# GpSimd issues each indirect row fetch one slab later in its order, in the heads' stage

### What does this kernel compute?

```python
def peer_ffn(x, w_q, sub_keys, u, v):
    ...
        q = (xi @ w_q).reshape(n, PEER_HEADS, 2, PEER_KEY_DIM)
        s = jnp.einsum('nhpc,hpkc->nhpk', q, sub_keys).astype(jnp.float32)
        ts, ti = lax.top_k(s, PEER_TOPK)
        cand_s = (ts[:, :, 0, :, None] + ts[:, :, 1, None, :]).reshape(...)
        cand_i = (ti[:, :, 0, :, None] * PEER_NKEYS + ti[:, :, 1, None, :]).reshape(...)
        best_s, best_p = lax.top_k(cand_s, PEER_TOPK)
        idx = jnp.take_along_axis(cand_i, best_p, axis=-1)
        gate = jax.nn.softmax(best_s, axis=-1)
        act = jax.nn.gelu(jnp.einsum('nd,nhkd->nhk', xi, u[idx]).astype(jnp.float32), approximate=False)
        return jnp.einsum('nhk,nhkd->nd', (gate * act).astype(xi.dtype), v[idx])
```

### What does the change do?

GpSimd issues the fetches that stood right behind a slab's low part behind the next slab's low part. The first of them in turn 1 stands behind the second low part; the last two of each turn stand behind the first low part of the turn that follows. No instruction is added or left out.

```diff
+            def turn_fetches(h, j):
+
+                if 0 < h < PH - 1:
+                    if j == 0 and h == 1:
+                        pool.wait_ge(own_turned, 1)
+                    for k in range((h - 1) * TURN_PICKS + j * TURN_PICKS // TURN,
+                                   (h - 1) * TURN_PICKS + (j + 1) * TURN_PICKS // TURN):
+                        if j == 0 or k % TOP == 0:
+                            pool.wait_ge(head_done, k // TOP + 1)
+                        own_fetch(k)
+                elif h == PH - 1 and j >= TURN - ROWS_G:
+                    k = HEAD_PICKS + j - (TURN - ROWS_G)
+                    pool.wait_ge(head_done, k // TOP + 1)
+                    own_fetch(k)
+
             for h in range(PH + 1):
                 for j in range(TURN if h < PH else 2 * GAP):
                     n = LOW_POOL + h * TURN + j
                     cut_low_scaled(pool, n // SLOTS, slot(n))
-                    if 0 < h < PH - 1:
-                        if j == 0 and h == 1:
-                            pool.wait_ge(own_turned, 1)
-                        for k in range((h - 1) * TURN_PICKS + j * TURN_PICKS // TURN,
-                                       (h - 1) * TURN_PICKS + (j + 1) * TURN_PICKS // TURN):
-                            if j == 0 or k % TOP == 0:
-                                pool.wait_ge(head_done, k // TOP + 1)
-                            own_fetch(k)
-                    elif h == PH - 1 and j >= TURN - ROWS_G:
-                        k = HEAD_PICKS + j - (TURN - ROWS_G)
-                        pool.wait_ge(head_done, k // TOP + 1)
-                        own_fetch(k)
+                    if j:
+                        turn_fetches(h, j - 1)
+                    elif h:
+                        turn_fetches(h - 1, TURN - 1)
```

### What did one profiled run look like?

One profiled execution on the slowest core, in us unless ns is written; L12 is line 12 of the kernel. 1 busy time (PEld: TensorE's weight loads), 2 busy tenths in 40 slices (PEclk: granted clock), 3 DMA queues, 4 the chain that ended last, 5 costly groups with the idle time before them and its releaser, 6 DMA issues.

```text
span 2404.6 us, 38221 instructions
## 1 busy us (share of the span) xinstructions
PE 2322.7 (97%) x13522; PEld 1292.4 (54%) x13522; DVE 1695.5 (71%) x2994; ACT 1104.2 (46%) x1677; POOL 552.2 (23%) x418
## 2 busy tenths in 40 slices
PE   8999999999999999999999999999999999999998
PEld 4446764555555566655555555554444444443454
DVE  5327765688999989977888888877443448775235
ACT  4266433666665788853333333344422233332133
POOL 0000001667788631124222222112000010000001
PEclk9999999999999999999999999999999999999988
DMA  5200022688889669999999999914233323333321
GB/s 181 78 27 1 1 71 88 190 282 298 311 320 325 212 225 339 347 336 360 377 362 359 359 356 360 373 54 127 84 114 105 97 79 105 100 101 96 105 70 53
DMA packets 164872, 470.67 MB, mean 196 GB/s; under 512 B 17745, under 2 KB 70737, under 8 KB 163985
## 3 DMA queue, kind: packets, MB, share of 16 engines
q1 hardware_dynamic: 109312, 289.48, 35.7%
q0 software_dynamic: 36864, 134.23, 15.1%
q10 hardware_dynamic: 18576, 45.36, 5.0%
HBM read 421.56 MB, written 47.45 MB: 195 GB/s over the span
## 4 chain that ended last, share of the span: by engine, by line
PE 76%; DVE 15%; issue 3%; ACT 2%; DMA 2%; DVEq 1%; POOL 1%; SPq 0%; ACTq 0%
PE psum L552 23%; PE psum L553 22%; PE psum L554 22%; DVE arena L2115 4%; DMA arena<-in_urows,arena 1%; DVEq L2040 1%; PE psum L434 1%; PE psum L1140 1%; PE psum L1017 1%; PE psum L1141 1%; PE psum L895 1%; DVE arena L526 1%; DVE arena L1911 1%; POOL arena L532 1%; DVE arena L477 0%
## 5 line engine op out<-in xcount | busy, mean ns | idle before, releaser
L552 PE MATMUL psum<-arena 128*128 128x384 f16 (+2 forms) x3648 | 1261.8, 347 | 28.2 <-issue 8.9
L553 PE MATMUL psum<-arena 128*128 128x384 f16 (+2 forms) x3648 | 1264.2, 347 | 0.0
L554 PE MATMUL psum<-arena 128*128 128x384 f16 (+2 forms) x3648 | 1257.2, 346 | 0.0
L552 PEld LDWEIGHTS psum<-arena 128*128 128x128 f16 x3648 | 354.5, 97 | 362.5 <-issue 46.1
L554 PEld LDWEIGHTS psum<-arena 128*128 128x128 f16 x3648 | 353.7, 97 | 324.0 <-issue 6.8
L553 PEld LDWEIGHTS psum<-arena 128*128 128x128 f16 x3648 | 353.9, 97 | 310.5 <-issue 6.5
L526 DVE SCALAR_TENSOR_TENSOR arena<-arena 128x1024 f16<-128x1024 f32 x216 | 265.7, 1233 | 289.1 <-ACT arena L513 288.0
L513 ACT ACTIVATE arena<-arena 128x1024 f16<-128x1024 f32 x216 | 226.3, 1051 | 244.7 <-PE psum L554 233.3
L1670 ACT ACTIVATE arena<-arena 128x1024 f16<-128x1024 f32 x128 | 135.3, 1057 | 300.2 <-PE psum L554 278.6
L532 POOL TENSOR_TENSOR arena<-arena 128x1024 f16<-128x1024 f32 x104 | 228.6, 2198 | 95.6 <-ACT arena L521 94.1
L445 POOL TENSOR_TENSOR arena<-arena 128x512 f32<-128x512 f32 x15 | 19.8, 1319 | 901.8 <-ACT arena L399 901.8
(11 more groups left out here) (258 smaller groups left out, 2224.4 us busy)
## 6 DMA issues: line engine op xcount, KB each, us to landing
arena<-in_w SPq DMA_DIRECT2D x320, 512.0 KB
arena<-in_v SPq DMA_DIRECT2D x128, 512.0 KB
early_activations<-arena ACTq DMA_DIRECT2D x124, 192.0 KB
arena<-early_activations SPq DMA_DIRECT2D x124, 192.0 KB
gate_matrix<-arena ACTq DMA_DIRECT2D x5, 4096.0 KB, 16.5
arena<-gate_matrix SPq DMA_DIRECT2D x32, 640.0 KB
arena<-in_xT SPq DMA_DIRECT2D x4, 512.0 KB, 5.8
arena<-in_urows,arena POOLq DMA_INDIRECT x128
```

Of the source, the lines that this page charges most:

```text
L552: nc.tensor.matmul(ps, a_h, b_h, start=first, stop=False)
L553: nc.tensor.matmul(ps, a_h, b_l, start=False, stop=False)
L554: return nc.tensor.matmul(ps, a_l, b_h, start=False, stop=last)
```

### How long did it take before?

| | us |
|---|---|
| median of 3 runs | 2408.44 (2406.14 to 2415.27) |
| the profiled execution | 2406.34 |
| its span | 2404.6 |
| TensorE busy | 2322.7 (97%) |
| VectorE busy | 1695.5 (71%) |
| ScalarE busy | 1104.2 (46%) |
| GpSimd busy | 552.2 (23%) |
| TensorE waiting for L532, 4 times | 5.6 |
| GpSimd's fetches waiting for L2102, 440 to 800 us, 6 times | 36.0 |
| VectorE's L2115 waiting for fetched rows, 440 to 800 us, 12 times | 21.4 |
| ScalarE's idle time before L1580, 440 to 800 us | 22.0 over 5 turns, longest 5.5, and 7.8 once |

### What was expected?

TensorE was taken as busy nearly throughout, with VectorE keeping step in the heads' stage. VectorE's losses, 4.8 us once and about 20 over six turns, some 25, less 2.8 to spare, put 22 us on TensorE's path: 2430 us, range 2417 to 2439.

### What happened to the run time?

The kernel now needs 1.2% more time.

The change makes the kernel slower: 2441.67 us (2440.67 to 2443.93, 4 runs) against 2410.79 us (2406.14 to 2415.27, 4 runs), a ratio of 1.0122 with a 95% interval of 1.0103 to 1.0141. The direction was forecast, the size was not: 30.9 us between the medians where 22 were predicted, and the time lies 2.7 us above the top of the range.

A forecast was written before the change was run, and what follows sets the result against it.

The forecast's parts named there:

- VectorE keeps TensorE's step at the end of this stage: Heads' stage: VectorE, busy 52.31 of a late turn's 53.60 us, has under 3 us to spare before TensorE waits.
- a turn's last two rows come late: Turn boundary: last two fetches issue behind the next turn's first low part, held by ScalarE's exponential; last lands 580.3 to 581.0.
- each turn loses 3.2 to 3.9 us by it: VectorE, last dot products of each of six turns: waiting for late rows costs 3.2 to 3.9 us, about 20 us together.
- the time from a fetch's issue to its dot product: Landing time of a fetched row, taken as 5.2 to 5.9 us after issue to place the last row's arrival.
- turn 1 loses 4.8 us once: Turn 1: the fetch issued at 480.00 moves to about 484.8, behind a low part and another fetch; VectorE loses 4.8 us.
- the 5.6 us in which TensorE waited for low parts: TensorE's waits for GpSimd's low parts: the most the change can remove, gained only in waiting earlier for VectorE.

### Why the prediction had the direction and the cause right and the size wrong

The main cause of the slowdown: GpSimd works its instructions in order, and the change put the last two row fetches of each turn behind a low part that cannot start before ScalarE's exponential, which waits for VectorE itself. VectorE then stood 3.9 to 5.6 us in each of six turns in front of the rows, 27.6 us in all, and TensorE, which goes on only when VectorE's last head has ended, went on 31.9 us later. With those two fetches put back and all others left late, the kernel took 2416.34 us, ratio 1.0011 to the kernel before; with those two alone moved it took 2433.05 us, ratio 1.0083; the whole change is at 1.0122.

- That VectorE keeps TensorE's step at the end of this stage, and that its delay passes on but for under 3 us: right. VectorE's path through the stage grew by 34.5 us. VectorE's last head ended 2.8 us ahead of TensorE's first instruction behind the stage before the change and 0.2 after it, so 31.9 us arrived there.
- That a turn's last two rows come late by a wait that runs from VectorE through ScalarE and GpSimd back to VectorE: right. In the second fetching turn the low part started 2.6 us behind VectorE's differences (L2068) in both kernels (568.94 to 571.57, and 580.48 to 583.11). With the exponential moved behind ScalarE's first cut, and no fetch moved back, VectorE's last five dot products of a turn wait for no row and the kernel took 2417.15 us, where the kernel before took 2412.08.
- That each turn loses 3.2 to 3.9 us by it, about 20 us in all (six times that is 19 to 23): this is the step that failed. It measured 4.5 to 5.0 us a turn, 27.8 in all. The second fetch did issue where the forecast put it, 6.2 us behind the differences. The term that was too small is the time from a fetch's issue to its dot product, taken as 5.2 to 5.9 us. Here the last dot product of a turn started 6.1 to 7.7 us behind its fetch's issue (586.67 to 593.05 in the second turn). The trace before already held more than the forecast took: among the rows that VectorE waited for, one came 6.3 us behind its issue (538.98 to 545.27) and one 8.4 (608.23 to 616.62). Why the rows take longer in this place stays open. The fetches come just as ScalarE is let go: between 580 and 596 us three slab loads and three stores of activations were issued, and the DMA engines' busy share went from 0.00 (582 to 584 us) to 0.95 (588 to 590). But they were as full, 0.80 to 1.00 from 478 to 486 us, around the fetch of 480.00 from which the forecast took its 5.9 us. No run took the other transfers away.
- That turn 1 loses 4.8 us once: about right. Its fifth dot product came 5.2 us later behind the first head's end (26.2 us in place of 21.0), and 3.9 of them were left by the time of the differences.
- Left out of the forecast: the last head, which fetches nothing for itself, took 38.6 us in place of 35.3. Two of its VectorE instructions (L2077 and L2086) took 3.8 us longer beside GpSimd's low parts. With the last two fetches alone moved the last head lost 0.8 us in its trace, so most of the 3.3 us seems to belong to the other fetches. These 3.3 us and the 8 us of the step above carry the time past the top of the range, by little: from the median of 2408.44 us that the forecast started at, the top stood for a loss of 30.6 us, and the medians lie 30.9 apart.
- That the 5.6 us in which TensorE waited for low parts are no gain: right, and more than that. They rose to 10.4 us; the longest, 5.67 us, ended behind the low part of 543.64, which stood in GpSimd's order behind a fetch that had waited 10.85 us for VectorE's head.

GpSimd's order can be read from the fetch at 585.41 us: its index was there from 542.2 us and its buffer from 569, and it left only when the low part ahead of it had ended at 585.27. The Trainium skill says in "Perfetto Trace Analysis", under "Tensor Engine Instruction (MATMUL, LD_WEIGHTS)", that ScalarE, VectorE and GpSimd are strictly first in, first out. The trace agrees, as far as this row shows it for GpSimd.

### What carries over to other kernels?

On an engine that works in order, a fetch inherits every wait of what stands ahead of it. Before moving one behind other work, follow what that work waits for; if the chain leads back to the fetch's own consumer, the consumer waits for itself once per turn, and the delay adds up over the turns. For the landing time take the whole spread that the trace holds (here 4.4 to 8.4 us from issue to dot product), not two rows from another place.

### What did the runs show of the hardware that was not expected?

A short VectorE instruction can take as long as the GpSimd tensor operation beside it. L2076, 64 elements a partition, took 0.19 us with no low part beside it (before, at 521.99), and 2.23 us from 594.20 on in the change, where a low part of 2.15 us ran from 594.21. Timelines of VectorE before, and of VectorE and GpSimd after:

```profile
521.99 0.19 DVE L2076 TENSOR_SCALAR arena<-arena 128x64 uint32<-128x64 uint32 x1
```

```profile
594.20 2.23 DVE L2076 TENSOR_SCALAR arena<-arena 128x64 uint32<-128x64 uint32 x1
```

```profile
594.21 2.15 POOL L532 TENSOR_TENSOR arena<-arena 128x1024 f16<-128x1024 f32 x1
```

In the last head L2077 took 2.14 us (0.18 before), starting 0.1 us behind a low part of 2.19 us, and the two of L2086 took 6.10 us (4.31 in the last head before; 2.36 in the second fetching turn of either kernel) while three low parts ran. Timelines of VectorE and GpSimd after, the last head:

```profile
863.21 2.14 DVE L2077 TENSOR_SCALAR arena<-arena 128x64 uint32<-128x64 uint32 x1
...
868.23 6.10 DVE L2086 TENSOR_TENSOR arena<-arena 128x1024 f32<-128x1024 f32 x2
```

```profile
863.11 2.19 POOL L532 TENSOR_TENSOR arena<-arena 128x1024 f16<-128x1024 f32 x1 [2.23 <-ACT arena L521]
...
866.95 9.37 POOL L532 TENSOR_TENSOR arena<-arena 128x1024 f16<-128x1024 f32 x3 [0.54 <-ACT arena L521]
```

Not every instruction is lengthened: the dot product at 584.06 us took its 1.22 us beside the low part of 583.11 to 585.27.

The Trainium skill says in "GPSIMD Engine Reference", under "Specifications", that GpSimd's interfaces to SBUF are shared with VectorE, with contention for VectorE instructions in a two-port mode or with two SBUF inputs. The trace agrees for L2086, with two such inputs, and for the dot product, one of whose two inputs lies in PSUM; whether L2076 and L2077 ran in a two-port mode it does not show. No run took the overlap away by itself.
